# A norm and the norm that follows it, taken from two sums of the same squares, in a transformer of eight feed-forward blocks

**Profile.** How to read it: one execution, slowest core, us unless ns; L and a number is a source line. 1 busy time by engine, 2 the same in 40 slices (tenths; PEclk the granted TensorE clock), 3 DMA queues, 4 the chain that set the end, 5 groups by cost and what they waited for, 6 DMA issues and landing times.

```text
span 2484.2 us, 35662 instructions
## 1 busy us (share of the span) xinstructions
PE 2367.3 (95%) x13952; PEld 2028.2 (82%) x13952; DVE 1753.8 (71%) x1989; ACT 1402.3 (56%) x1696; POOL 71.2 (3%) x101
## 2 busy tenths in 40 slices
PE   7999999999999999999998999899999799978999
PEld 6888877888888887788887888777887688855887
DVE  6776887787577578878756766676765577565773
ACT  6564556565465455656645546656655465565652
POOL 3000202000000011000000000000000000000000
PEclk9999999999999999999999999999999899988999
DMA  6555545555555554446554554224555355522553
GB/s 215 192 186 182 184 149 154 171 182 188 185 188 189 189 181 145 147 158 198 186 187 153 186 186 153 84 72 155 186 186 167 103 187 186 186 85 68 188 187 133
DMA packets 344288, 410.30 MB, mean 165 GB/s; under 512 B 7680, under 2 KB 291526, under 8 KB 344176
## 3 DMA queue, kind: packets, MB, share of 16 engines
q1 hardware_dynamic: 339952, 399.30, 48.4%
q0 software_dynamic: 4000, 9.37, 1.6%
q10 hardware_dynamic: 224, 0.07, 0.0%
HBM read 407.51 MB, written 1.20 MB: 165 GB/s over the span
## 4 chain that ended last, share of the span: by engine, by line
PE 74%; DVE 14%; ACT 7%; issue 4%; DMA 1%; SPq 0%; ACTq 0%; DVEq 0%
PE ps L538 44%; PE ps L541 22%; DVE wlo L1567 3%; ACT whi L1086 2%; DVE negm L1654 2%; DVE Lmix L1649 1%; ACT accT L1122 1%; DVE accT L1576 1%; DVE Lmix L1680 1%; PE ps L879 1%; PE ps L881 1%; PE ps L880 1%; ACT Lmix L1172 1%; DMA raw<-in_w_mem_kv 1%; PE ps L565 1%
## 5 line engine op out<-in xcount | busy, mean ns | idle before, releaser
L538 PE MATMUL ps<-h,whi 128*128 128x512 f32 x3896 | 1243.1, 400 | 6.5 <-DVE h L1590 6.5
L1567 DVE TENSOR_TENSOR wlo<-raw,whi 128x2048 fp32r<-128x2048 f32 x377 | 862.5, 2289 | 316.9 <-ACT whi L1086 316.3
L541 PEld LDWEIGHTS ps<-h,wlo 128*128 128x128 f32 x3896 | 735.9, 189 | 178.6
L1086 ACT ACTIVATE whi<-raw 128x2048 fp32r<-128x2048 f32 x377 | 721.0, 1914 | 239.8 <-DMA raw<-in_ffn_w_down 166.4
L541 PE MATMUL ps<-h,wlo 128*128 128x256 f32 x3896 | 775.7, 280 | 0.0
L538 PEld LDWEIGHTS ps<-h,whi 128*128 128x128 f32 x3896 | 596.4, 189 | 22.3 <-issue 20.9
L538 PE MATMUL ps<-act,whi 128*128 128x512 f32 x1408 | 441.8, 395 | 0.0
L1122 ACT ACTIVATE accT<-ps 128x512 f32<-128x512 f32 x263 | 156.0, 593 | 396.4 <-PE ps L541 395.9
L541 PEld LDWEIGHTS ps<-act,wlo 128*128 128x128 f32 x1408 | 264.5, 188 | 62.7
L1576 DVE TENSOR_TENSOR accT<-ps,accT 128x512 f32<-128x512 f32 x219 | 151.2, 691 | 195.5 <-ACT accT L1122 193.5
L541 PE MATMUL ps<-act,wlo 128*128 128x256 f32 x1408 | 281.0, 281 | 0.0
(11 more groups left out here) (327 smaller groups left out, 2088.2 us busy)
## 6 DMA issues: line engine op xcount, KB each, us to landing
raw<-in_ffn_w_gate SPq DMA_DIRECT2D x88, 1024.0 KB, 5.2
raw<-in_ffn_w_up SPq DMA_DIRECT2D x88, 1024.0 KB, 5.2
raw<-in_ffn_w_down SPq DMA_DIRECT2D x88, 1024.0 KB, 5.0
raw<-in_w_in SPq DMA_DIRECT2D x30, 1024.0 KB, 5.5
raw<-in_w_gate SPq DMA_DIRECT2D x24, 1024.0 KB, 5.1
raw<-in_w_in_a SPq DMA_DIRECT2D x13, 1024.0 KB, 5.1
raw<-in_w_branch SPq DMA_DIRECT2D x12, 1024.0 KB, 5.0
raw<-in_w_o SPq DMA_DIRECT2D x8, 1024.0 KB, 4.9
```

Of the source, the lines that this page charges most:

```text
L538: mm(dst, whi[:, r, col:col + P], rhs, start=first, stop=False, skip_group_check=True)
L541: return mm(dst[:, 0:SEQ], wlo[:, r, col:col + P], rhs[:, 0:SEQ], start=False, stop=last, skip_group_check=True)
L1086: fn(whi[:, gr % RING, :], raw[:, gr % RING, :], ACT.Copy).then_inc(hi_done, 1)
L1567: v.tensor_tensor(wlo[:, gr % RING, :], raw[:, gr % RING, :], whi[:, gr % RING, :].bitcast(F32), ALU.subtract)\
```

**Starting point.**

- time, median of 3 runs: 2490.49 us (2485.95 to 2492.55)
- time of the profiled execution: 2485.95 us
- its span: 2484.2 us
- TensorE busy (matmuls): 2367.3 us, 95%
- VectorE busy: 1753.8 us, 71%
- ScalarE busy: 1402.3 us, 56%
- mean granted TensorE clock: 0.979 of full speed
- share of TensorE in the chain that ended last: 74%

**Task.**

```python
def rms_norm(x, g):
    y = x * lax.rsqrt(jnp.mean(x * x, axis=-1, keepdims=True) + EPS)   # EPS = 1e-6
    return y * g

def first_block(...):
    ...
        x = x + 0.5 * swiglu(h, ffn_w_gate[l, 1], ffn_w_up[l, 1], ffn_w_down[l, 1])
    return rms_norm(x, final_g)

def second_block(x, ...):
    for l in range(DEPTH):
        x = x + 0.5 * swiglu_2(rms_norm_2(x, ffn1_norm[l]), ffn1_w_gate[l], ffn1_w_up[l], ffn1_w_down[l])
        ...
```

**Patch.** The norm of the last layer is no longer a step of its own in the plan. Write r for 1/sqrt(mean(x^2) + EPS) and f for the final gain. The norm of x * r * f has mean square r^2 * mean(x^2 f^2), and EPS can be taken into the sum, so that r cancels: the factor of the fifth block is 1/sqrt(mean(x^2 (f^2 + EPS)) + EPS^2), to be multiplied into the product with h = x * f * g. While the fourth block's last sums are added, VectorE forms a second, weighted sum of the squares beside the plain one. The statistics are two products in place of one, into the two halves of a PSUM bank, inside the first products of the fifth block. ScalarE takes two logarithms and two exponentials in a row. x is scaled by r and f in slots 1 to 4 of the fifth block's down projection. The gains f^2 + EPS and f * g are formed once, near the start.

```diff
-        PLAN += [("stats",), ("normed",), ("ffn", 2 * l + 1, None if l else g + 24)]
-    PLAN += [("stats", "now"), ("final",),
-             ("stats",), ("norm", R_FFN1, True), ("ffn", 4, R_MIX),
+        PLAN += [("stats",), ("normed",), ("ffn", 2 * l + 1, R_FFN1 if l else g + 24)]
+    PLAN += [("stats", "both"), ("normed",), ("ffn", 4, R_MIX),
...
 TensorE, statistics()
-                mm(ps[:, 4, 0:SEQ], one, sq[:, 0, :], start=True, stop=True).then_inc(filled[4], 1)
+                if stats_due.pop() == "both":
+                    mm(ps[:, 4, 0:SEQ], one, sqw[:, 0, :], start=True, stop=True)
+                    mm(ps[:, 4, SEQ:], one, sq[:, 0, :], start=True, stop=True).then_inc(filled[4], 1)
+                else:
+                    mm(ps[:, 4, 0:SEQ], one, sq[:, 0, :], start=True, stop=True).then_inc(filled[4], 1)
...
 ScalarE, mean_log() and mean_root()
+                if stats_due and stats_due[0] == "both":
+                    fn(rstd[:, :], ps[:, 4, 0:SEQ], ACT.Ln, bias=gain(1, R_EPS), scale=1.0 / D_MODEL)
+                    fn(rstdf[:, :], ps[:, 4, SEQ:], ACT.Ln, bias=epsc[:, 0:1], scale=1.0 / D_MODEL).then_inc(drained[4], 1)
...
                 fn(rstd[:, :], rstd[:, :], ACT.Exp, scale=-0.5).then_inc(rstd_ready, 1)
+                if stats_due.pop() == "both":
+                    fn(rstdf[:, :], rstdf[:, :], ACT.Exp, scale=-0.5).then_inc(final_rstd, 1)
...
 ScalarE, PLAN step "norm"
                     for j in range(4):
                         norm_pair(j, arg[0], n.x - 4)
-                        if arg[1]:
-                            squares(j, n.x - 4)
...
 VectorE
-            def sum_squares(j):
+            def sum_squares(j, weighted=False):
                 n.squares += 1
                 dve.wait_ge(sq_ready, n.squares)
+                if weighted:
+                    for i in range(2):
+                        k = 2 * j + i
+                        if j == 0:
+                            ins = v.tensor_scalar(sqw[:, i, :], sq[:, k, :], gain(1, R_BOTH + k), None, ALU.mult)
+                        else:
+                            ins = v.scalar_tensor_tensor(sqw[:, i, :], sq[:, k, :], gain(1, R_BOTH + k), sqw[:, i, :], ALU.mult, ALU.add)
+                    link(ins)
+                    if j == 3:
+                        v.tensor_tensor(sqw[:, 0, :], sqw[:, 0, :], sqw[:, 1, :], ALU.add)
                 if j:
                     link(v.tensor_tensor(sq[:, 0:2, :], sq[:, 0:2, :], sq[:, 2 * j:2 * j + 2, :], ALU.add))
                 if j == 3:
                     v.tensor_tensor(sq[:, 0, :], sq[:, 0, :], sq[:, 1, :], ALU.add).then_inc(sum_done, 1)
...
 VectorE, small_vectors()
+                link(v.tensor_tensor(both, g_last, g_last, ALU.mult))
+                link(v.tensor_scalar(both, both, EPS, None, ALU.add))
+                link(v.tensor_tensor(g_ffn, g_ffn, g_last, ALU.mult))
+                link(v.memset(cols[:, 1, R_EPS:R_EPS + 1], EPS * EPS))
...
-                elif kind == "final":
-                    dve.wait_ge(rstd_ready, n.n)
-                    for k in range(KT):
-                        ins = v.scalar_tensor_tensor(xT[:, k, :], xT[:, k, :], gain(0, R_FINAL + k), rstd[:, :], ALU.mult, ALU.mult)
-                        if k % 2:
-                            ins.then_inc(x_ready, 1)
-                    n.x += 4
...
 VectorE, down projection
                     for s in range(FT // 2):
                         if s:
                             split(n.g + s + AHEAD, n.g + s + AHEAD)
+                        if arg[0] == 4 and 1 <= s <= 4:
+                            dve.wait_ge(final_rstd, 1)
+                            for k in (2 * s - 2, 2 * s - 1):
+                                ins = v.scalar_tensor_tensor(xT[:, k, :], xT[:, k, :], gain(0, R_FINAL + k), rstdf[:, :],
+                                                             ALU.mult, ALU.mult)
+                            ins.then_inc(x_ready, 1)
+                            n.x += 1
                         if s in (5, 10):
+                            dve.wait_ge(x_ready, n.x + 2 * (s // 5) - 2)
...
-                                    sum_squares(j)
+                                    sum_squares(j, weighted=arg[0] == 3)
```

More of the change, by code:

```diff
@@ L38 @@
 R_NORM, R_FINAL, R_FFN1, R_MIX, R_MEM, R_KV, R_FFN2 = 0, 48, 56, 72, 88, 104, 112
-R_BG, R_LB, R_HG, R_SUB, R_MQ, R_MK, R_FQ, R_FK, R_FB = 0, 48, 54, 55, 57, 59, 61, 62, 63
+R_BG, R_LB, R_HG, R_SUB, R_MQ, R_MK, R_FQ, R_FK, R_FB, R_BOTH, R_EPS = 0, 48, 54, 55, 57, 59, 61, 62, 63, 64, 72
 def constants():
@@ L258, in mixed_transformer @@
         vm = at("vm", 82 * K, [P, DEPTH, 2, SEQ])
+        sqw = at("sqw", 56 * K, [P, 2, SEQ])
+        rstdf = at("rstdf", 58 * K, [P, SEQ])
         onat = at("onat", 0, [P, TT, D_MODEL])
@@ L320, in mixed_transformer @@
         sq_ready, sum_done, rstd_ready = sem("sq_ready"), sem("sum_done"), sem("rstd_ready")
+        final_rstd = sem("final_rstd")
         h_hi, h_lo = sem("h_hi"), sem("h_lo")
@@ L586, in narrow_duo @@
                 narrow(range(4), g + 1, 1, rhs)
-                stats_due.pop()
                 statistics()
@@ L749, in _ @@
                 elif kind == "stats":
[L750 to L753, removed]
-                elif kind == "final":
-                    n.x += 4
+                    stats_due.append(arg[0] if arg else "one")
                 elif kind in ("norm", "normed"):
@@ L823, in _ @@
                     n.f += 1
-                    n.x += 4
+                    n.x += 8 if arg[0] == 4 else 4
                 elif kind == "mix":
@@ L1092, in mean_log @@
                 act_e.wait_ge(filled[4], n.fill[4])
-                fn(rstd[:, :], ps[:, 4, 0:SEQ], ACT.Ln, bias=epsc[:, 0:1], scale=1.0 / D_MODEL).then_inc(drained[4], 1)
+                if stats_due and stats_due[0] == "both":
+                    fn(rstd[:, :], ps[:, 4, 0:SEQ], ACT.Ln, bias=gain(1, R_EPS), scale=1.0 / D_MODEL)
+                    fn(rstdf[:, :], ps[:, 4, SEQ:], ACT.Ln, bias=epsc[:, 0:1], scale=1.0 / D_MODEL).then_inc(drained[4], 1)
+                else:
+                    fn(rstd[:, :], ps[:, 4, 0:SEQ], ACT.Ln, bias=epsc[:, 0:1], scale=1.0 / D_MODEL).then_inc(drained[4], 1)
             def mean_root():
@@ L1313, in _ @@
                     n.f += 1
+                    if arg[0] == 4:
+                        n.x += 4
                     for s in range(FT // 2):
@@ L1717, in small_vectors @@
                 link(v.tensor_scalar(halves, halves, 0.5, None, ALU.mult))
+                both = cols[:, 1, R_BOTH:R_BOTH + KT]
+                g_last = cols[:, 0, R_FINAL:R_FINAL + KT]
+                g_ffn = cols[:, 0, R_FFN1:R_FFN1 + KT]
+                link(v.tensor_tensor(both, g_last, g_last, ALU.mult))
+                link(v.tensor_scalar(both, both, EPS, None, ALU.add))
+                link(v.tensor_tensor(g_ffn, g_ffn, g_last, ALU.mult))
+                link(v.memset(cols[:, 1, R_EPS:R_EPS + 1], EPS * EPS))
                 lb = cols[:, 1, R_LB:R_LB + 6]
@@ L1799, in _ @@
                         norm_pair(j, arg[0])
-                    if arg[1]:
-                        for j in range(4):
-                            sum_squares(j)
                     n.h += 1
```

**Outcome.** Change in run time: -0.56%.

The changed kernel took 2476.61 us (median of 6 runs, 2470.91 to 2479.48), the kernel before on the same occasion 2490.36 us (6 runs, 2485.95 to 2492.55). The ratio is 0.9944, with a 95% interval of 0.993 to 0.9958: faster by 13.8 us, with 10.5 to 17.4 us inside the interval.

What follows compares the result with a forecast made beforehand. TensorE was taken to bound the kernel almost everywhere, standing still between the fourth and fifth blocks. The sum 10.8 + 2.0 - 1.2 = 11.6 us less gave 2479 us, 8 in 10 between 2473 and 2485.

Steps and rivals of the forecast that it cites:

- The mechanism that the prediction named: Fourth to fifth block: the serial passage becomes the ordinary one, statistics running in the middle of the next block's products.
- The idle time: Between the fourth block's last product and the fifth's first: 10.8 us in which TensorE does only the statistics, saved.
- The slow clock behind the idle time: From 1330 us, granted clock 0.81, 45 matmuls against 60: 2.5 us less 0.4 still idle, about 2.0 us saved.
- The cost inside the block: At the fifth block's statistics: TensorE waits about 0.8 us and the second product costs 0.4, together 1.2 us added.
- the weights: VectorE's weighted sum behind the last addition to x: some 2.1 us before waits between dependent operations, perhaps 2.5.
- VectorE has room: The scalings of x move into a down projection where VectorE has room; no cost was put down for them.
- The danger named in the prediction: Late weighted sum and longer logarithms delay VectorE's weight splits, four-slot ring runs dry over several slots: 2499 us; slower: 0.02.
- No time comes back later: Behind the passage: no time comes back later, since TensorE is full from 1340 us on already.

**Why the prediction was right.**

It said 2479 us (2473 to 2485), and the changed kernel took 2476.61 us against 2490.36. The main cause of the gain is that TensorE's idle time between the fourth and fifth blocks is gone, because products of the fifth block now run while the sums of squares are formed. The passage, taken in both traces between the same two products (the last of the fourth block and one early in the fifth), took 42.50 us before and 31.05 us after. With one thing put back, the two statistics products ahead of the fifth block's products, it took 40.08 us again, and that kernel kept only 3.5 us of gain over the kernel before (2482.08 against 2485.6 us, run together). The mechanism that the prediction named is the one that the runs show. Its terms were off by 0.1 to 0.4 us each, partly in opposite directions, so that the closeness of their sum is in part luck.

The terms of the sum, one by one:

- The idle time was put at 10.8 us. From the last pair of the fourth block to the first of the fifth it was 11.17 us before (1319.27 to 1330.44) and is 0.24 us after (1321.03 to 1321.27): 10.93 us less. Of the passage's whole gain, 2.42 us remain with the statistics put ahead of the products, where TensorE waits for the sums again and only the chain is shorter; the other 9.03 us need the products that run while the sums are formed.
- The slow clock behind the idle time was put at 2.0 us, from the number of products in ten microseconds at a granted clock of 0.81. From the first pair of the fifth block to the last one ahead of the statistics it was 8.39 us before (1330.44 to 1338.83) and 6.76 us after (1321.27 to 1328.03), so 1.63 us. With the idle time of the old kernel filled by products nobody reads, the clock stayed at 1.00 and the passage shrank by nearly the same 1.65 us, from 42.50 to 40.85. The estimate from whole stretches was 0.4 us too large; in the passage the clock was a small part of the gain, as predicted. In the kernel before, the first pair of the fifth block, behind 6.46 us of idle time, took 1.19 us at a granted clock of 0.50, which is the lower of the clock's two levels, 1.2 GHz; without the idle time it takes 0.62 us at 1.00, 2.4 GHz. The Trainium skill, page "TensorE: Matmul & The Clock Gate", section "Part 1: The HAM clock gate (the "warmup" mystery)", says that the array runs at 1.2 GHz when it has been idle and at 2.4 GHz when it is busy; the trace agrees, with these two times of the pair.
- The cost inside the block was put at 1.2 us: 0.8 of waiting for the weighted sum and 0.4 for the second statistics product. It is 1.09 us (from the pair of products ahead of the statistics to the pair behind them 0.48 us before, 1.57 after). Of this the timeline marks 0.42 as waiting for the sum, half of what was put down, and the second product starts 0.51 us behind the first. The sums end 4.04 us after the first weighted operation (1324.66 to 1328.70); without the weights the passage from the second to the third block needed 1.88 us (688.88 to 690.76), so the weights add 2.2 us. The prediction had worked out 2.1 us and allowed 2.5; with 2.2 in place of 2.5 its own sum gives 0.5 us of waiting, close to what was measured.
- Together: 10.93 + 1.63 - 1.09 = 11.47 us, beside 11.45 us between the two products and 11.6 us in the prediction. The three figures follow on each other in time, so their agreement with the 11.45 us says only that nothing else changed up to the second of the two products.
- "VectorE has room" for the scalings of x in the down projection: they run there from 1455.4 us on, and no engine is shown waiting for them. Placed at the start of the block instead they cost 1.02 us, because a PSUM bank was then emptied too late. In the changed kernel this bank is emptied at 1338.99 us and TensorE takes it at 1339.59 us, so there was 0.6 us of room; each of the two is one execution. The danger named in the prediction, that VectorE falls behind at the start of the block and TensorE runs short over several slots, did not come about: in the changed kernel no idle time is marked on TensorE from 1321 to 1500 us but the 0.42. A mild form of it came with the scalings placed at the start of the block: one wait of 0.78 us, which the later place avoids.
- "No time comes back later" can't be read from one pair of traces. In the profiled pair the rest of the kernel was 5.0 us longer after the change (1.8 ahead of the passage, 3.2 behind), while the median gain, 13.8 us, is 2.3 us more than the passage's. The stretch behind the passage, with the same products, was 1117.33 us before and 1120.55 after; with the statistics put ahead of the fifth block's products it was 1117.53, with the old kernel's idle time filled 1117.45, and with x scaled early 1112.71, at a granted clock of 0.96 or 0.97. The change and the kernel with the statistics put ahead do the very same work there, and differ by 3.0 us. So I put both differences down to spread between executions, and the granted clock bears this out: behind the passage it stood at 0.50 for 92 us in the changed kernel's execution, for 82 us in the kernel before and for 75 us with x scaled early (added up from the clock records of the three traces). Between the longest and the shortest that is 17 us at half speed, by estimate up to 8.5 us of lost time, and they differ by 7.84 us. What is left open is the total: the gain of the passage, 11.45 us, lies inside the measured interval of 10.5 to 17.4 us, but whether the 2.3 us beyond it are spread or a small effect elsewhere was not settled, and the prediction did not work them out.

**What to carry to other kernels.**

A norm's factor that is constant along the contracted axis can be pulled out of a product, and so can a second norm that follows at once, if the statistics of the second are written as a weighted sum of the same squares. What that wins is mainly not the operations saved but the products that can start before the factor is known (here 9.03 of 11.45 us): look at where TensorE stands still, and let the factor arrive when the sums are taken out of PSUM. Put the work that is no longer urgent where its engine has slack in that very stretch, not just on average: VectorE was busy 71% of the time, and the 3.25 us of scalings ahead of the sum that empties one PSUM bank still cost 1.02 us.

**What the runs showed that was not expected.**

The kernel before took 2490.36 us on one occasion and 2485.6 us on another, and the stretch behind the passage, with the same products on TensorE, differed by up to 8 us between executions (1112.71 to 1120.55 us). Executions of one kernel are quicker where the mean granted clock is higher: the changed kernel took 2479.48 us at 0.978 and 2470.91 us at 0.983, the kernel before 2489.63 us at 0.977 and 2484.22 us at 0.981. The part that the change touches can be compared apart from this, by dividing both traces at the same products: its gain of 11.45 us splits into terms that can each be read from the timeline. For a change of half a per cent, such a stretch tells more than the total, as long as its own clock is read beside it.
